# Inner inverse levels of a chunked Delta rule: full 128x128 products formed as two 64x64 corners

## The diff under test

In the first three levels each product is formed as two 64x64 products, rows and columns 0 to 63 and rows and columns 64 to 127, issued in turn for each head. The copy of X and the subtraction from R, which handled 128x512 in one instruction, handle the two corners in one instruction each. The transpose, the masks, the buffers and the last level stay.

```diff
+        CORNERS = HALF[0]
...
-                        early, late = HALF[d] if l == NL - 1 else (slice(0, P), slice(0, P))
-                        act.activation(v["X"][late, :, early], v["A"][1][late, :, early], ACT.Copy).then_inc(e["X_set"], 1)
+                        for late, early in [HALF[d][::-1]] if l == NL - 1 else [(q, q) for q in CORNERS]:
+                            m = act.activation(v["X"][late, :, early], v["A"][1][late, :, early], ACT.Copy)
+                        m.then_inc(e["X_set"], 1)
...
+            def by_corners(out, lhsT, rhs):
+
+                for h in range(HEADS):
+                    for q in CORNERS:
+                        m = pe.matmul(out[q, h, q], lhsT(q, h), rhs(q, h), start=h == 0, stop=True, skip_group_check=True)
+                return m
...
-                            m = by_heads(v["A"][1], lambda h: v["M"][:, l, h, :], lambda h: v["Tm"][:, h, :])
+                            m = by_corners(v["A"][1], lambda q, h: v["M"][q, l, h, q], lambda q, h: v["Tm"][q, h, q])
...
-                            m = by_heads(v["A"][0], lambda h: v["X"][:, h, :], R)
+                            m = by_corners(v["A"][0], lambda q, h: v["X"][q, h, q], lambda q, h: v["R"][r][q, h, q])
...
-                        early, late = HALF[d] if l == NL - 1 else (slice(0, P), slice(0, P))
-                        dve.tensor_tensor(v["R"][r][early, :, late], v["R"][r][early, :, late], v["A"][0][early, :, late],
-                                          ALU.subtract).then_inc(e["R_set"], 1)
+                        for early, late in [HALF[d]] if l == NL - 1 else [(q, q) for q in CORNERS]:
+                            m = dve.tensor_tensor(v["R"][r][early, :, late], v["R"][r][early, :, late], v["A"][0][early, :, late],
+                                                  ALU.subtract)
+                        m.then_inc(e["R_set"], 1)
```

More of the change, by code:

```diff
@@ L1031, in inverse @@
                 for d, v, e in lanes:
-                    R = lambda h: v["R"][r][:, h, :]
                     if n == 0:
```

## The program it belongs to

```python
lmat = jnp.where(strict, jnp.einsum('bhnid,bhnjd->bhnij', kb, k) * decay, 0.0)
tinv = lax.linalg.triangular_solve(lmat + eye, jnp.broadcast_to(eye, lmat.shape),
                                   left_side=True, lower=True, unit_diagonal=True)
w = jnp.einsum('bhnij,bhnjd->bhnid', tinv, kb * jnp.exp(gc)[..., None])
u = jnp.einsum('bhnij,bhnjd->bhnid', tinv, v * beta[..., None])
```

## Baseline

| What | Value |
|---|---|
| Measured times | 2893.54, 2893.27, 2898.09 us; median 2893.54 |
| Profiled execution | span 2895.5 us |
| Busy over the span | PE 90%, PEld 80%, DVE 64%, POOL 44%, ACT 35% |
| Busy in 1100 to 1150 us (Delta stage) | PE 48.46, PEld 45.10, DVE 38.68, ACT 21.64, POOL 29.09 us of 50; granted clock 1.00 |
| One step of the Delta stage, start to start of its last level (1106.37 to 1137.07) | 30.70 us |
| Level to level within it (1127.84 to 1132.74) | 4.90 us |
| 16 PE instructions of a full product of both directions, start to next start (1130.00 to 1131.85) | 1.85 us |
| Copy of X on ACT, 128x512 and 64x256 | 597 and 378 ns |

### Profiler output for the unedited kernel

The page is one execution under the profiler, slowest core; times in us unless marked ns, Lnnn a source line. Parts: engine busy times, 40 slices in busy tenths (PEclk is TensorE's granted clock), DMA queues, the critical chain, the costliest instruction groups (busy, mean ns, idle before and its releaser), DMA issues. The chain is left out here.

```text
span 2895.5 us, 44875 instructions
## 1 busy us (share of the span) xinstructions
PE 2605.8 (90%) x14945; PEld 2310.2 (80%) x14946; DVE 1840.1 (64%) x2201; ACT 1017.0 (35%) x2174; POOL 1279.8 (44%) x949
## 2 busy tenths in 40 slices
PE   4998998998986999999979995798999999999991
PEld 3998998998984899999968884586787888878770
DVE  6366465574562777777763335879867766688783
ACT  6154163262362343343432222232233333333223
POOL 3122212212213667667632220465666666666660
PEclk6999999999997999999999997899999999999995
DMA  5012111111113222222124445398678777787777
GB/s 167 10 61 65 37 47 54 47 45 45 56 44 84 68 67 78 62 67 81 30 97 145 145 146 216 125 315 307 191 226 271 232 232 232 241 297 237 229 263 275
DMA packets 223043, 408.22 MB, mean 141 GB/s; under 512 B 14408, under 2 KB 103736, under 8 KB 222904
## 3 DMA queue, kind: packets, MB, share of 16 engines
q1 hardware_dynamic: 207624, 350.91, 34.8%
q0 software_dynamic: 15296, 55.59, 8.2%
HBM read 326.01 MB, written 80.44 MB: 140 GB/s over the span
## 5 line engine op out<-in xcount | busy, mean ns | idle before, releaser
L502 PE MATMUL project_proj<-hT_high,project_w_high 128*128 128x412 f32 (+3 forms) x1392 | 476.5, 342 | 26.6 <-POOL project_w_low L463 9.5
L502 PE MATMUL project_proj<-hT_low,project_w_high 128*128 128x412 f32 (+3 forms) x1392 | 475.4, 342 | 0.0
L502 PE MATMUL project_proj<-hT_high,project_w_low 128*128 128x412 f32 (+3 forms) x1392 | 475.1, 341 | 0.0
L1889 PE MATMUL experts_h<-experts_w_high,experts_xT_high 128*128 x832 | 338.7, 407 | 20.4 <-DVE experts_w_low L1789 12.5
L1789 DVE TENSOR_TENSOR experts_w_low<-experts_w_whole,experts_w_high 128x2048 fp32r<-128x2048 f32 x128 | 335.0, 2617 | 4.4
L468 POOL TENSOR_TENSOR project_squares_low<-project_squares_whole,project_squares_high 128x410 fp32r<-128x410 f32 (+1 forms) x72 | 77.8, 1080 | 586.7 <-ACT project_squares_high L590 586.7
L1889 PE MATMUL experts_h<-experts_w_low,experts_xT_high 128*128 x832 | 333.6, 401 | 0.0
L1889 PE MATMUL experts_h<-experts_w_high,experts_xT_low 128*128 x832 | 328.6, 395 | 0.0
L502 PEld LDWEIGHTS project_proj<-hT_high,project_w_high 128*128 128x128 f32 (+1 forms) x1392 | 261.7, 188 | 33.3 <-issue 20.9
L1787 DVE CAST experts_w_high<-experts_w_whole 128x2048 fp32r<-128x2048 f32 x128 | 199.3, 1557 | 112.5 <-DMA experts_w_whole<-in_w_dram 112.2
L502 PEld LDWEIGHTS project_proj<-hT_low,project_w_high 128*128 128x128 f32 (+1 forms) x1392 | 261.8, 188 | 5.0 <-issue 0.9
(11 more groups left out here) (302 smaller groups left out, 5514.6 us busy)
## 6 DMA issues: line engine op xcount, KB each, us to landing
experts_w_whole<-in_w_dram SPq DMA_DIRECT2D x128, 1024.0 KB, 8.7
experts_w_whole<-in_w_dram SPq DMA_DIRECT2D x32, 2048.0 KB, 13.3
delta_qkv<-feat SPq DMA_DIRECT2D x36, 768.0 KB, 4.9
project_w_whole<-in_w_tiles_dram SPq DMA_DIRECT2D x28, 512.0 KB, 3.8
feat<-project_out SPq DMA_DIRECT2D x48, 205.0 KB, 2.0
x_rows<-output_x SPq DMA_DIRECT2D x19, 512.0 KB, 6.3
xn_rows<-output_xn SPq DMA_DIRECT2D x19, 512.0 KB, 6.4
normalise_x<-in_x_dram SPq DMA_DIRECT2D x18, 512.0 KB, 3.6
```

What stands on the lines that cost most here:

```text
L502: r = pe.matmul(dst, w[s][:, kt, 0:m], x[:, kt, lo:hi], start=kt == 0 and i == 0, stop=kt == KD - 1 and i == 2)
L1889: m = pe.matmul(out[:, :], x[p][:, kt, :], w, start=kt == 0 and i == 0, stop=kt == KD - 1 and i == 2)
```

## On the chip

Change in run time: +0.93%.

The changed kernel is slower: 2924.38 us (median of 4 runs, 2919.63 to 2928.30) against 2895.82 us before (4 runs). The ratio is 1.0093, with a 95% interval of 1.0078 to 1.0108, so about 27 us more; the two profiled executions have spans of 2917.9 and 2895.5 us. The difference lies in the Delta stage: from its first product of the keys to the last product of its scan it takes 590.4 us (921.13 to 1511.56) instead of 565.5 us (922.09 to 1487.59).

What follows compares the result with a forecast made beforehand. TensorE was taken to bound the Delta stage, busy 48 of every 50 us; 0.7 us saved per step over 18 steps gave 12 to 13 us, hence 2881 us, with 2867 to 2912 in 8 cases of 10.

Steps and rivals of the forecast that it cites:

- Side by side or in turn: Inverse levels: neighbouring products in opposite quarters run side by side, 0.6 us less for each of a level's two products.
- The estimate of 1.24 us for 32: Products of the full inverse levels: 32 instructions of 64x64 take about 1.24 us instead of 1.85 us for 16 full ones.
- the 77 ns: Half-size level: time per 64x64 instruction, from 16 of them in 1.24 us, one quarter per direction.
- The strongest rival: Inverse levels: quarters take turns, 32 instructions take 2.48 us, about 2920 us in all; slower by over 0.2% given 0.27.
- The gain at the full clock: Three full inverse levels: first gains about 0.6 us, second almost nothing, third a little; 0.7 us of a step.
- Splitting the copies and subtractions: Inverse levels: a 0.69 us subtraction becomes two of 0.41 us, a 0.60 us ScalarE copy two of 0.38 us.
- The step that failed: Inverse levels: DVE's work rises to about 4.8 us per level, so most of TensorE's freed 1.2 us brings no gain.

Runs made afterwards that it cites:

- either set of fillers: The change plus useless full products per step, against the kernel before: 19 in the first sizes, 2907.19 us; 14 cut to the gaps, 2887.44 us.

## Review

### Why the prediction was wrong

**The main cause: the clock of TensorE.** The change makes the products shorter than the work of DVE and ScalarE between them, so TensorE waits in the inverse levels: up to 0.95 us for a transpose and 0.40 us for a copy. Of every 50 us there it was busy 42 to 45 instead of 48 to 49. Behind those levels its granted clock fell from 1.00 to 0.50, from 2.4 to 1.2 GHz, in every step, and the 16 products of the keys at the start of the next tile, which the change does not touch, took 3.2 to 3.8 us instead of 2.05 us. When the waits were filled with useless products cut to their length, and nothing else was altered, the clock stayed at 1.00 after the first step, each step took 30.17 us instead of 31.7 to 33.0 us, and the kernel 2887.44 us instead of 2924.38 us. That is 37 us for the clock (the kernel before took 2895.82 and 2897.63 us in the two comparisons): with its fall the change is 0.93% slower than the kernel before, with the clock held by the fillers 0.35% faster. The Trainium skill says under "What's actually happening" in TensorE: Matmul & The Clock Gate that "the default state is throttled, and activity releases the throttle"; these two runs agree, with 0.50 in the changed kernel and 1.00 in the filled one.

What brings the clock down in a given step is not shown. The waits in the levels are one reading, and the fillers fit it; but the kernel before has one such fall too, and with every corner product formed twice TensorE was as busy as before, 48 to 49 of 50 us, and the clock still fell in 9 of 16 steps.

**Side by side or in turn: right.** The prediction leaned on neighbouring products in opposite quarters running at the same time. They do: the two quarters start 7 ns apart, and each keeps the 58 ns from one product to the next that one quarter has alone in the last level, so 16 instructions of 64x64 take 0.51 to 0.53 us. The estimate of 1.24 us for 32 was even too high; it is about 1.03 us, because the 77 ns that it was built on take in a pause between the two directions. The strongest rival, quarters that take turns because both corners write one accumulator bank, did not happen. The Trainium skill's rule that it rested on (TensorEngine Tiling (Array Packing), Gotcha 1) does not agree with this trace, where both corners write one bank at that pace. That this rival was priced at about 2920 us, close to the 2924 us measured, is a coincidence: its mechanism is absent, and its 2.48 us for 32 instructions in turn rest on the same 77 ns (32 at 58 ns would be 1.9 us by estimate, about what the full products took).

**The gain at the full clock: nearly right in sum.** The prediction counted 0.7 us per step, because DVE would cash in most of what TensorE frees. With the clock held by fillers a step falls from 30.69 to 30.17 us, 0.52 us, and the kernel gains 10 us where 12 to 13 were forecast. Its parts came out otherwise, and in part cancel: the first level gains 0.6 us as counted, the second 0.4 us where almost nothing was counted, the third loses 0.2 us where a little was to be gained, and the last level loses another 0.2 us. DVE does set the pace: from one level's first subtraction to the next's it is 4.90 us in the changed kernel (1133.57, 1138.47), as in the kernel before (4.89 us, 1131.10 to 1135.99), and now this is all its own work, two subtractions of 0.85, two transposes of 0.71, the state's 1.12 and the output's 0.68 us, 4.92 us by the sum.

**Splitting the copies and subtractions: underestimated.** The prediction put the split at 0.13 us per subtraction; the pair takes 0.85 us where the whole took 0.67 us on average, 0.18 us more. With full products as before and only the copies and subtractions split, an undisturbed step took 31.90 us instead of 30.69, 1.2 us more, and the kernel 2935.61 us, because the clock fell in two of three steps there too. In the change the shorter products more than pay for it at the full clock (30.17 us). So the split is a cost, but by itself not what made the change slower.

**The step that failed** is the one that took time freed on TensorE as a gain or, at worst, as nothing: "most of the 1.2 us that TensorE frees there is not cashed". In this kernel the freed time that was not cashed was paid for. The prediction had no term for the clock, and the clock's term is 37 us, three times the gain that was forecast and of the other sign. With half of the change alone (first product in corners, second product and subtraction whole) the same shows on a smaller scale: 29.8 us in steps without a fall, 31.4 to 31.5 us in steps with one, 2894.29 us in all against 2897.63 us before in that comparison.

### What to carry to other kernels

Before the products of a TensorE-bound stage are made smaller, look for what ends last once they are: if it is another engine, TensorE will wait, and as here the clock may fall and the loss land on dense work behind the waits that the change never touched. Read the granted clock in stretches of a few microseconds and not over the whole span (0.945 before, 0.940 after), and compare a group of instructions that was not changed (here the keys' products, 2.05 us against 3.2 to 3.8 us). Products that nobody needs, put into gaps that are long enough for them, are a quick test of whether the clock is the cause; here they turned a loss of 0.93% into a gain of 0.35%.

### What the runs showed of the hardware that was not expected

- Products in one 64x64 quarter follow each other at 58 ns. With opposite quarters in alternation each keeps its 58 ns, 7 ns apart, though both write one accumulator bank; with the start of each group that is 32 to 33 ns per instruction. Full ones need 116 ns (16 in 1.85 us, a short pause between the directions included). Doubling the corner products kept that pace: 64 in 2.06 us.
- A filler of two full products (four instructions) between corner products takes 0.64 us from its start to theirs, one of four products (eight instructions) 1.09 us (1139.91 to 1141.00), each about 0.2 us more than its instructions need at the 112 ns of an unbroken row of full ones (16 in 1.79 us, 1117.57 to 1119.36 in the kernel before). That this goes into the switch of shapes and back is an inference.
- The clock fell in every step of the change (TensorE busy 42 to 45 of 50 us), and of the 16 steps after the first in 11 with full products and split copies and subtractions (47 to 48), in 9 with every corner product formed twice (48 to 49), in 7 with only the first product in corners (46 to 48), in 1 before (48 to 49) and in none with either set of fillers (50 of 50). The busy time of a stretch alone does not put these in order, and what decides on a single step was not settled.
- In all of these kernels, after the first step, it was the keys' products right behind the last level that ran at the low clock: 3.2 to 3.8 us with a fall, 2.05 us without.
